# Attention bias looked up by position bucket when the inputs are laid out, and loaded as one tile

**Profile.** How to read it: one execution, slowest core, us unless ns; L and a number is a source line. 1 busy time by engine, 2 the same in 40 slices (tenths; PEclk the granted TensorE clock), 3 DMA queues, 4 the chain that set the end, 5 groups by cost and what they waited for, 6 DMA issues and landing times.

```text
span 765.4 us, 6416 instructions; the slowest of 8 cores (752.7 to 765.4 us)
## 1 busy us (share of the span) xinstructions
PE 548.7 (72%) x2120; PEld 268.4 (35%) x2120; DVE 458.0 (60%) x1026; ACT 190.8 (25%) x399; POOL 217.3 (28%) x215
## 2 busy tenths in 40 slices
PE   3899999996698887496669666968666777443333
PEld 2555676775254442232223222322222353100000
DVE  3466588986665856555658538648455421685554
ACT  5354596653031130020021200202000221211001
POOL 3100000004433234243455235435432000434520
PEclk9899999999699999987898779889999996655555
DMA  9999799999999999999999999999999999899995
GB/s 264 294 334 334 245 314 304 285 321 329 328 337 322 334 335 333 340 330 332 332 334 340 331 334 323 335 335 329 327 337 337 299 333 335 269 336 334 336 337 189
DMA packets 44769, 244.46 MB, mean 319 GB/s; under 512 B 5504, under 2 KB 5936, under 8 KB 24256
## 3 DMA queue, kind: packets, MB, share of 16 engines
q0 software_dynamic: 25984, 177.33, 69.4%
q1 hardware_dynamic: 18752, 66.72, 27.3%
HBM read 243.64 MB, written 0.39 MB: 319 GB/s over the span
## 4 chain that ended last, share of the span: by engine, by line
DMA 49%; PE 31%; DVE 9%; issue 4%; POOL 4%; ACT 2%; SPq 1%; another core or an unknown queue 1%; DVEq 0%; POOLq 0%; ACTq 0%
DMA uv<-experts,expert 28%; DMA one_hot<-one_hot 14%; PE ps L1222 10%; DMA raw<-stream 7%; PE ps L1066 4%; PE ps L1097 3%; POOL uv L415 3%; PE ps L1068 3%; PE ps L1067 3%; DVE w_lo L708 2%; PE ps L1247 2%; DVE uv L870 2%; PE ps L1133 1%; DVE diag L887 1%
## 5 line engine op out<-in xcount | busy, mean ns | idle before, releaser
L1222 PE MATMUL ps<-uv,diag 128*128 128x512 f32 x512 | 263.7, 657 | 59.0 <-DVE diag L887 58.0
L415 POOL DMA_INDIRECT uv<-experts,expert x158 | 187.0, 1183 | 343.3 <-PE ps L1222 213.2
L870 DVE CUSTOM_DVE_ANT_0 uv<-uv,h_sb 128x1024 f32<-128x1024 f32 x160 | 195.6, 1222 | 91.5 <-DMA uv<-experts,expert 91.3
L1222 PEld LDWEIGHTS ps<-uv,diag 128*128 128x128 f32 x512 | 99.2, 207 | 215.2 <-DVE diag L887 108.8
L538 ACT ACTIVATE act_v<-dot 128x1 f32<-128x1 f32 x160 | 32.3, 202 | 345.9 <-DVE dot L870 344.2
L708 DVE TENSOR_TENSOR w_lo<-raw,w_hi 128x1024 fp32r<-128x1024 f32 x72 | 85.8, 1221 | 44.1 <-ACT w_hi L480 43.7
L887 DVE TENSOR_SCALAR diag<-ident,act_v,gate 128x128 f32<-128x128 f32 x128 | 50.2, 393 | 97.1 <-ACT act_v L538 97.1
L480 ACT ACTIVATE w_hi<-raw 128x1024 fp32r<-128x1024 f32 x72 | 76.0, 1063 | 58.7 <-DMA raw<-stream 16.8
L1228 PE MATMUL ps<-uv,diag 128*32 128x256 f32 x256 | 34.6, 635 | 64.4 <-DVE diag L887 64.4
L1247 PE MATMUL ps<-one_hot,rel_b 32*16 32x512 f32 x16 | 15.1, 1043 | 58.0 <-DMA one_hot<-one_hot 58.0
L1066 PE MATMUL ps<-w_hi,hT_hi 128*128 128x512 f32 x96 | 41.8, 435 | 6.3 <-DVE hT_lo L735 4.4
(11 more groups left out here) (222 smaller groups left out, 532.0 us busy)
## 6 DMA issues: line engine op xcount, KB each, us to landing
raw<-stream SPq DMA_DIRECT2D x124, 512.0 KB, 16.3
gb<-ln_gb POOLq DMA_DIRECT2D x8, 384.0 KB, 9.9
uv<-experts,expert POOLq DMA_INDIRECT x158, 21.0
keys<-keys POOLq DMA_DIRECT2D x2, 1024.0 KB, 17.8
ws_rows<-ws_rows POOLq DMA_DIRECT2D x1, 768.0 KB, 15.3
x_sb<-x_win SPq DMA_DIRECT2D x1, 512.0 KB, 3.6
gain<-mix SPq DMA_DIRECT2D x1, 512.0 KB, 4.9
ws<-ws POOLq DMA_DIRECT2D x1, 512.0 KB, 10.3
```

What stands on the lines that cost most here:

```text
L415: pool.indirect_dma_start(uv[:, n % UV, :], None, a[f"experts{layer}"], bass.IndirectOffsetOnAxis(expert[:, s:s + 1], 0)).then_inc(uv_in[n ...
L870: nc.vector.tensor_tensor_reduce(uv[:, r, 0:D], uv[:, r, 0:D], h[:], 1.0, 0.0, ALU.mult, ALU.add, dot[:, s:s + 1]).then_inc(dot_done, 1)
L1222: mm = nc.tensor.matmul(ps[:, ACC + half, :], diag[:, at_diag, :], uv[:, r, D + half * HALF:D + (half + 1) * HALF], start=s == 0, stop=last)
```

**Old kernel.**

| | before |
|---|---|
| time, median of 3 runs | 766.58 us (765.19 to 770.1) |
| span of the profiled execution | 765.4 us (the slowest of 8 cores, 752.7 to 765.4) |
| busy: TensorE, VectorE, ScalarE, GpSimd | 548.7, 458.0, 190.8, 217.3 us |
| bytes moved, mean rate | 244.46 MB, 319 GB/s |
| TensorE idle ahead of the one-hot products (L1247), all on the one-hot load | 58.0 us |
| the one-hot load's share of the chain that ended last | 14% |
| VectorE's add of the mask | 0.689 us, begun at 574.7 us |
| first of the bias's matmuls that read `att_bias` | 606.4 us |

**Reference program.**

```python
def swa_mixer(h, rel_bias, w_qkv, b_qkv, sinks, w_o, b_o):
...
    qpos = (W_CHUNKS - 1) * CHUNK + jnp.arange(CHUNK)
    kpos = jnp.arange(BAND)
    bucket = t5_bucket(kpos[None, :] - qpos[:, None])
    bias = rel_bias[bucket].astype(jnp.float32).transpose(2, 0, 1)
    bias = bias.reshape(ATT_KV_HEADS, ATT_GROUP, CHUNK, BAND)
...
    logits = jnp.einsum('bcqhgd,bcshd->bchgqs', q, kb).astype(jnp.float32) + bias
...
def reference(...):
    for layer in range(DEPTH):
        h = rmsnorm(x, norm_mix_g[layer])
        x = x + gmlp_mixer(...)      # layer 0
        x = x + swa_mixer(...)       # layer 1
        h = rmsnorm(x, norm_ffn_g[layer])
        x = x + peer_ffn(...)        # both: 128 experts a token, picked by score
    return rmsnorm(x, norm_out_g)
```

**Patch.** The host looks the bias up by bucket, in the order of the tile, and hands each core a 128x4x128 input. GpSimd loads it with one DMA of 256 KB after the loads of the attention's bias rows and ahead of the first gather. The one-hot tiles, the bias table's load, the eight matmuls, copies and stores, the scratch and its four loads are gone. VectorE adds the mask at slot 8 in place of slot 118. The hunks that only drop the names of semaphores are left out.

```diff
--- before.py
+++ after.py
@@ -114,18 +114,10 @@
 
 
 
-REL = OWN * P
-REL_ROUNDS = 8
-REL_COLS = REL // REL_ROUNDS
-REL_LOAD_AT = tuple(42 + 8 * r for r in range(REL_ROUNDS))
-REL_MM_AT = tuple(36 + 8 * r for r in range(REL_ROUNDS))
-REL_COPY_AT = tuple(37 + 8 * r for r in range(REL_ROUNDS))
-REL_STORE_AT = tuple(48 + 8 * r for r in range(REL_ROUNDS))
-BIAS_LOAD_AT = 108
-BIAS_MASK_AT = 118
-
-
-CONSTS = 6
+BIAS_MASK_AT = 8
+
+
+CONSTS = 5
 ATT_ROWS = 5
 
 
@@ -227,16 +219,14 @@
         att_bias = take("att_bias", [P, KV_HEADS, P])
         mask = take("mask", [P, P])
         sink = take("sink", [P, KV_HEADS])
-        rel_b = take("rel_b", [BUCKETS, HEADS])
 
 
 
         h0 = region(11 * KB)
         hT_hi, hT_lo, hT_ext = within(h0, h0 + 11 * KB, ("hT_hi", [P, DC, P], F32R), ("hT_lo", [P, DC, P], F32R),
                                       ("hT_ext", [P, DC, EXT], F32))
-        hT, one_hot, rel_rows, kv_bias, out_bias_q = within(
-            h0, h0 + 11 * KB, ("hT", [P, DC, P], F32), ("one_hot", [BUCKETS, REL_COLS], F32),
-            ("rel_rows", [HEADS, REL_COLS], F32), ("kv_bias", [P, HALF], F32), ("out_bias_q", [P, QUARTER], F32))
+        hT, kv_bias, out_bias_q = within(
+            h0, h0 + 11 * KB, ("hT", [P, DC, P], F32), ("kv_bias", [P, HALF], F32), ("out_bias_q", [P, QUARTER], F32))
 
 
         w0 = region(8 * KB)
@@ -417,7 +407,7 @@
 
             pool.memset(ones[:], 1.0).then_inc(consts_set, 1)
             pool.memset(eps[:], EPS).then_inc(consts_set, 1)
-            for to, name in ((iota, "iota"), (rel_b, "rel_bias"), (mask, "mask"), (sink, "sink"),
+            for to, name in ((iota, "iota"), (mask, "mask"), (sink, "sink"),
                              (gain_cols, "gain_cols"), (q_bias, "q_bias")):
                 pool.dma_start(to[:], a[name]).then_inc(const_in, DONE)
             for to, name in ((ws, "ws"), (ws_ext, "ws_ext"), (bs, "bs")):
@@ -438,28 +428,12 @@
             for to, name in ((copies, "copies"), (aq_bias, "aq_bias"), (out_bias_q, "out_bias_q"), (kv_bias, "kv_bias"),
                              (gain_q, "gain_q")):
                 pool.dma_start(to[:], a[name]).then_inc(att_rows_in, DONE)
+            pool.dma_start(att_bias[:], a["rel_bias"]).then_inc(att_bias_in, DONE)
 
             pool.wait_ge(h_done, 3 * HALVES)
             pool.dma_start(gain[:, 0:QUARTER], a["ffn1_q"]).then_inc(gain_in, DONE)
 
             for s in range(SLOTS[0]):
-                if s in REL_LOAD_AT:
-                    r = REL_LOAD_AT.index(s)
-                    if r:
-
-                        pool.wait_ge(rel_mm, r)
-                    pool.dma_start(one_hot[:], a["one_hot"][r]).then_inc(one_hot_in, DONE)
-                if s in REL_STORE_AT:
-                    r = REL_STORE_AT.index(s)
-                    pool.wait_ge(rel_copied, r + 1)
-                    pool.dma_start(a["rel_scratch"][:, r * REL_COLS:(r + 1) * REL_COLS], rel_rows[:]).then_inc(
-                        rel_stored, DONE)
-                if s == BIAS_LOAD_AT:
-                    pool.wait_ge(rel_stored, REL_ROUNDS * DONE)
-                    for j in range(KV_HEADS):
-                        kv = 2 * (j % 2) + j // 2
-                        pool.dma_start(att_bias[:, j, :], a["rel_scratch"].rearrange(
-                            "h (t k) -> (h t) k", k=P)[kv * P:(kv + 1) * P, :]).then_inc(att_bias_in, DONE)
                 gather(0, s)
 
 
@@ -545,12 +519,6 @@
                             for after, step in ((Q_OUT, query_out), (Q_TURNED, query_turned), (Q_SCORED, query_scored)):
                                 if s == at_slot + after:
                                     step(u)
-                    if layer == 0 and s in REL_COPY_AT:
-                        r = REL_COPY_AT.index(s)
-                        act.wait_ge(rel_mm, r + 1)
-                        if r:
-                            act.wait_ge(rel_stored, r * DONE)
-                        nc.scalar.activation(rel_rows[:], ps[0:HEADS, 2, :], ACT.Copy).then_inc(rel_copied, 1)
 
             nc.scalar.preload_act_table(ACT.Sqrt)
             act.wait_ge(consts_set, 2)
@@ -876,7 +844,7 @@
                         if i == GATE_AFTER:
                             unit_gate(layer, u + 1)
                     if layer == 0 and s == BIAS_MASK_AT:
-                        dve.wait_ge(att_bias_in, KV_HEADS * DONE)
+                        dve.wait_ge(att_bias_in, DONE)
                         nc.vector.tensor_tensor(att_bias[:], att_bias[:], mask[:].unsqueeze(1).broadcast_to(
                             [P, KV_HEADS, P]), ALU.add).then_inc(mask_added, 1)
 
@@ -1239,13 +1207,6 @@
                                 query_turn(u)
                             elif after == Q_SCORE:
                                 query_score(u)
-                    if layer == 0 and s in REL_MM_AT:
-                        i = REL_MM_AT.index(s)
-                        pe.wait_ge(one_hot_in, DONE * (i + 1))
-                        if i:
-                            pe.wait_ge(rel_copied, i)
-                        nc.tensor.matmul(ps[0:HEADS, 2, :], rel_b[:], one_hot[:], start=True, stop=True).then_inc(
-                            rel_mm, 1)
 
             pe.wait_ge(ident_in, DONE)
             transposes(h, h_done, 0)
@@ -1373,7 +1334,6 @@
 
 
             pe.wait_ge(mask_added, 1)
-            pe.wait_ge(rel_copied, REL_ROUNDS)
             for e in range(2):
                 nc.tensor.matmul(ps[:, 2 + e, 0:2 * P], ident[:], att_bias[:, 2 * e:2 * e + 2, :], start=True, stop=False,
                                  skip_group_check=True)
@@ -1475,15 +1435,13 @@
     return c, own, max(c - 1, 0)
 
 
-def rel_one_hot(core):
+def rel_buckets(core):
 
     import numpy as np
 
     _, own, _ = window(core)
     key_at = np.concatenate([own, np.arange(CHUNK) - CHUNK])
-    bucket = buckets((key_at[None, :] - own[:OWN, None]).astype(np.int32)).reshape(-1)
-    hot = (np.arange(BUCKETS)[:, None] == bucket[None, :]).astype(np.float32)
-    return hot.reshape(BUCKETS, REL_ROUNDS, REL_COLS).transpose(1, 0, 2)
+    return buckets((key_at[None, :] - own[:OWN, None]).astype(np.int32))
 
 
 def kernel(**inputs):
@@ -1534,7 +1492,6 @@
                    + np.arange(P)[None, None, :] % OWN).astype(np.float32),
         "token_sum": (np.arange(P)[:, None] % OWN == np.arange(P)[None, :] % OWN).astype(np.float32),
         "iota": np.tile(np.arange(TOPK, dtype=np.float32), (P, 1)),
-        "rel_bias": w["rel_bias"],
         "sink": np.repeat(w["att_sinks"][0].reshape(2, 2, 4).transpose(2, 1, 0).reshape(4, KV_HEADS), OWN, axis=0),
         "mix0": w["norm_mix_g"][0], "ffn0": w["norm_ffn_g"][0],
         "ln_gb": np.stack([w["sg_ln_g"][0].reshape(SG_GROUPS, -1), w["sg_ln_b"][0].reshape(SG_GROUPS, -1)],
@@ -1578,14 +1535,14 @@
             "ws_ext": ws_ext.transpose(0, 2, 1, 3).reshape(P, EXT_GROUPS, P),
             "ws_rows": np.concatenate([ws, ws_ext.reshape(SG_GROUPS, EXT, P)], axis=1).transpose(2, 0, 1),
             "bs": np.concatenate([b_s[:, own_at, :][:, own], b_s[:, before_at, :]], axis=1).T,
-            "one_hot": rel_one_hot(core),
+            "rel_bias": w["rel_bias"][rel_buckets(core)].reshape(OWN, P, 2, 2, KV_HEADS).transpose(4, 0, 3, 2, 1).reshape(
+                P, KV_HEADS, P),
             "mask": mask,
         }
         maps.append(everyone | {k: np.ascontiguousarray(v) for k, v in mine.items()})
 
     nc = bacc.Bacc("TRN2", target_bir_lowering=False, num_devices=1)
     aps = {k: nc.dram_tensor(k, v.shape, F32, kind="ExternalInput").ap() for k, v in maps[0].items()}
-    aps["rel_scratch"] = nc.dram_tensor("rel_scratch", (HEADS, REL), F32, kind="Internal").ap()
     out = nc.dram_tensor("y", (P, QUARTER), F32, kind="ExternalOutput").ap()
     build(nc, aps, out)
     r = run_bass_kernel_spmd(nc, maps, core_ids=list(range(CORES)))
```

More of the change, by code:

```diff
@@ L294, in build @@
         x_in = [sem("x_in_win"), sem("x_in_ext")]
-        (ident_in, token_sum_in, gain0_in, gain_in, bias_rows_in, const_in, ws_rows_in, ws_in, keys_in, one_hot_in, last_u_in,
-         rel_stored, att_bias_in, att_rows_in, y_out) = (
+        (ident_in, token_sum_in, gain0_in, gain_in, bias_rows_in, const_in, ws_rows_in, ws_in, keys_in, last_u_in,
+         att_bias_in, att_rows_in, y_out) = (
             sem(n) for n in (
             "ident_in", "token_sum_in", "gain0_in", "gain_in", "bias_rows_in", "const_in", "ws_rows_in", "ws_in",
-            "keys_in", "one_hot_in", "last_u_in", "rel_stored", "att_bias_in", "att_rows_in", "y_out"))
+            "keys_in", "last_u_in", "att_bias_in", "att_rows_in", "y_out"))
         (hi_done, lo_done, pe_done, consts_set, own_sum_r_done, bias_hi_done, bias_lo_done, ssq_done,
@@ L304, in build @@
          diag_rstd_done, q_done, qT_mm, qT_done, score_mm, score_done, first_done, unit_done, gate_sub,
-         exp_done, dot_done, gelu_done, diag_done, slot_done, half_done, rel_mm, rel_copied, mask_added, rstd_mm, k_mm,
```

(3 more changed lines are left out.)

**Outcome.** Run time stayed within half a per cent, down by 0.43%.

The changed kernel took 762.57 us (median of 20 runs, 758.96 to 783.76) beside 765.26 us for the kernel before on the same chip (20 runs). The ratio is 0.9957, with a 95% interval of 0.9941 to 0.9972: faster by 3.3 us (2.1 to 4.5). Some runs of both kernels, on this chip and in the experiments, fell into a slower mode of the chip; every ratio here leaves them out, medians do not. A ratio is turned into us by the median of the kernel before that ran beside it.

A forecast was written before the change was run, and what follows sets the result against it. The prediction took the DMA engines to bound layer 0's expert stage. Eight rounds at 0.6 us each gave 4.8 us, the other terms about nothing: 766.6 - 4.8 = 761.8, said as 762 us, between 757 and 767 us 8 times in 10.

The forecast's parts named there:

- The 58 us wait is not there to be won: Layer 0's expert stage: TensorE's 58.0 us wait for one-hot tiles is mostly hidden, as nine buffers of gathers keep DMA engines moving.
- TensorE will wait for the gathers instead: Layer 0's expert stage: once the 58 us wait for one-hot tiles is gone, TensorE waits for the gathers themselves.
- Half of the gain is bytes, 2.3 us at 337 GB/s: Layer 0's expert stage: of 4.8 us gained, 2.3 us is the 0.79 MB of one-hot loads and stores taken out.
- The other half, 2.5 us, is small transfers and bursts: Layer 0's expert stage: the rest of the 4.8 us, 2.5 us, is the cost of small transfers and bursts after each wait.
- The gap of 0.6 us a round: Layer 0's expert stage: eight slots take 25.5 us with one-hot rounds, 24.9 us without; 4.8 us for eight rounds.
- The early load of 256 KB costs about nothing: Before the first gather: one 256 KB load replaces four 64 KB scratch loads, the same bytes moved earlier, so about nothing.
- The way to a slower kernel, bytes hidden in unused moments: Removed bytes were hidden in unused DMA moments; the 256 KB load before the gathers adds 0.8 us, perhaps as much again: 768 us.

**Why the prediction was right, and where it was not.**

The main cause: layer 0's expert stage runs at the pace of its DMA engines, and the change takes 0.79 MB of traffic out of it. Adding 3.15 MB back to the changed kernel, with nobody waiting for them, cost 11.2 us, so 0.79 MB is worth 2.8 us, of the 3.3 us (2.1 to 4.5) by which the kernel became faster. That the time would land near 762 us, inside 757 to 767, was right: it is 762.57 us, or 762.0 by the ratio. The steps fared less evenly.

- **The 58 us wait is not there to be won: right, and the largest call.** The prediction argued that a 64 KB load that lands 13 us after its issue stands behind gathers, and that nine buffers keep the DMA engines moving while TensorE stands (it stood for 7 of these 13 us). With a wait as long put into the changed kernel without any bytes (72.9 us in all), the ratio to the kernel before stayed at 0.9960. With the loads issued earlier in the old kernel, so that TensorE no longer waited for them, the ratio was 1.0012. The Trainium skill, page "DMA: Bandwidth & Descriptors", section "Anatomy of one DMA — SWDGE (gpsimd) path", says that any semaphore wait happens on the issuing sequencer and that the DMA engines just consume their queues. The traces agree: a DMA share of 0.99 from 300 to 500 us with the waits and without.
- **TensorE will wait for the gathers instead: right.** Its waits of the stage were 58.0 us on one-hot tiles and 58.0 us on diagonal tiles before, and 122.1 us on diagonal tiles after.
- **Half of the gain is bytes, 2.3 us at 337 GB/s: right in kind.** The measured price, 11.2 us for 3.15 MB, gives 2.8 us; 9.3 us, which is 337 GB/s, is inside its interval too.
- **The other half, 2.5 us, is small transfers and bursts: this is the term that was mis-sized.** The gap of 0.6 us a round was the pace of the rounds, 25.5 us, less 24.9 us for eight gathers at 337 GB/s, a rate read on one core in the 40 us after the rounds. Without the rounds the stage doesn't run at that rate: from 300 to 500 us the changed kernel moved 334.8 and 333.8 GB/s (mean of eight cores, two executions), beside 333.3 before. At 334 GB/s eight gathers take 25.1 us; the gap is then 0.4 us a round, 3.0 us for eight (an estimate), and bytes are 2.4 of them. So the sum made 4.8 us where 3.3 and, run again, 2.8 us were measured. No run found the missing half either: the wait and its bursts cost nothing, and 48 loads of 64 KB cost what eight of 384 KB did, to about 2 us. The eight stores to memory and the four reads back were not tried by themselves. What is left, 3.3 - 2.8 = 0.5 us, is smaller than any interval here. That the forecast time came so near is in part luck: the gain was put 1.5 us too high, and it was taken off 766.6 us, 1.3 us more than the 765.26 us of the kernel before beside the change; the two nearly cancel.
- **The early load of 256 KB costs about nothing: not refuted, not shown.** The first gather product stood at 196.8 us before and at 197.3 and 197.5 us in two executions after. An early load would cost the 0.8 us of its bytes there and give them back later; a late one wasn't tried.
- **The way to a slower kernel, bytes hidden in unused moments: refuted.** A DMA share of 0.99 leaves no such moments, and added bytes were paid in full. The Trainium skill, page "HBM Reference", section "Specifications (TRN2)", gives about 358 GB/s to a core when both cores of a pair stream; this stage, with all eight cores at it, got less, 333 GB/s (mean of eight cores, 300 to 500 us).

**What to carry to other kernels.**

A wait on the chain of waits is worth its length only if the bounding engines stop during it. Look at the DMA share of that stretch: at 0.99 beside a wait of 58 us, price a change by the bytes it moves (here 2.8 us for 0.79 MB) and not by the wait. Buffers in flight give such waits a free length: with nine buffers and a slot every 3.2 us, a stand of 9 us cost nothing and one of 16 us cost 6 us (each put into the changed kernel eight times). Where between them the cost begins was not measured.

**What was not expected of the hardware.**

TensorE's clock followed the wait and the time didn't. From 300 to 500 us the granted clock, mean of eight cores, was 0.83 in the kernel before, 0.97 in the changed kernel run again, and 0.83 again with the wait alone put back; and the time of the last two was the same. The two levels are 1.2 and 2.4 GHz. In the kernel before, on core 5, TensorE stood ahead of the product that began at 351.8 us; the clock was near the low level in the 10 us that hold it and at the high one in the next 10 us:

```profile
350.00:360.00 10.00, 8.17 (x11) 2.90 (x12) 5.00 (x13) 1.29 (x5) 0.94 (x1) 0.55 1.00 350
360.00:370.00 10.00, 9.90 (x24) 3.98 (x23) 9.96 (x38) 0.61 (x3) 8.32 (x7) 1.00 0.99 326
```

It also shows in the one-hot product of 32x512: 1044 ns (median) in the kernel before, after a stand of 7 us, and 592 ns with its load issued earlier, so that TensorE didn't stand ahead of it (the duration is min/median/max in ns):

```profile
L1247 PE MATMUL ps<-one_hot,rel_b x16: 1027/1044/1056, 326.2 to 505.6; 32*16 32x512 f32 x16
L1247 PE MATMUL ps<-one_hot,rel_b x16: 587/592/598, 314.2 to 492.9; 32*16 32x512 f32 x16
```

So the low clock was a sign of the stands and not a cost of its own while the DMA engines set the pace. The Trainium skill, page "TensorE: Matmul & The Clock Gate", section "What's actually happening", calls the throttled state the default and says that activity releases it. These rows agree: 0.55 after a stand, 1.00 once TensorE was busy.

The other surprise is the small price of small transfers: 64 KB loads with runs of 2 KB, queued among gathers of 1 MB, cost no more by the byte than loads six times their size, to about 2 us for 48 of them: 3.15 MB put back into the changed kernel cost 12.6 us in loads of 64 KB and 11.2 us in loads of 384 KB, by the ratios.
